# Fourteen modulation tiles folded by VectorE between later projections, and a branch input split block by block

## The diff under test

Of the 27 modulation tiles in the recurrence thirteen stay. The other fourteen are streamed one behind each of rg0 to rg7 and u0 to u5. VectorE multiplies such a tile by silu(c), adds its eight chunks to one, and TensorE sums that over the partitions with one matmul of 16 columns of ones. The sums are read in two further steps, and the `v` stage waits for the first. The halves of the split tiles may be made as far ahead as the ring of five allows. For the states, tables and output weights are loaded ahead of the inputs, and the rest of each u2 block is made between the scalings of x.

```diff
-MODB = [MODB_LATE * n // (2 * NR) for n in range(2 * NR + 1)]
+MODB_FOLD, MODB_LATE = 13, 27
+MODB = [MODB_FOLD * n // (2 * NR) for n in range(2 * NR + 1)]
+FOLDED = {f"rg{n}": MODB_FOLD + n for n in range(8)} | {f"u{n}": MODB_FOLD + 8 + n for n in range(6)}
...
+            def folded_modulation(name):                       # TensorE
+                if name in FOLDED:
+                    k = FOLDED[name]
+                    pe.wait_ge(S("mod_folded"), k - MODB_FOLD + 1)
+                    mm(mods[:, k - MODB_FOLD, :], wchunk(TILE[f"modb{k}"], 0), ones[:, 0:MS], True, True)\
+                        .then_inc(PE, 1)
             for u in range(NR):
                 project(f"rg{u}", h)
-            pe.wait_ge(S("mod_read"), KD + 1)
+                folded_modulation(f"rg{u}")
+            pe.wait_ge(S("mod_read"), KD + 2)
...
             token_major("v")
+            pe.wait_ge(S("v_read"), NB)
             for u in range(HG):
                 project(f"u{u}", h)
+                folded_modulation(f"u{u}")
...
             ve.wait_ge(S("lru_done"), 2 * NR)                  # VectorE, all scans done
...
+            def fold_modulation(name):
+                if name in FOLDED:
+                    t = TILE[f"modb{FOLDED[name]}"]
+                    tile_here(ve, t)
+                    w = slot(t, 0, D).rearrange("p (c w) -> p c w", w=P)
+                    link(TT(w, w, silu_c.unsqueeze(2).to_broadcast([P, KD, P]), ALU.mult))
+                    for half in (4 * P, 2 * P):
+                        link(TT(slot(t, 0, half), slot(t, 0, half), slot(t, half, half), ALU.add))
+                    TT(wchunk(t, 0), wchunk(t, 0), wchunk(t, 1), ALU.add).then_inc(S("mod_folded"), 1)
...
+            fold_modulation("rg0")
             for n in range(NR):
-                low_after(TILE[f"rg{n}"])
+                fold_modulation(f"rg{n + 1}")
+                low_after(TILE[f"rg{n}"], R)
+                low_of_modulation(f"rg{n}")
                 ve.wait_ge(S("rg_gelu"), n + 1)
                 link(TT(y[:, n, :], y[:, n, :], gt[:, n % 4, :], ALU.mult))
                 split(link, yr, n, y[:, n, :]).then_inc(S("yr_ready"), 1)
+            read_modulation(MODB_FOLD, MODB_FOLD + 8)
...
             for c in range(KD):
                 STT(x[:, c, :], x[:, c, :], C("gfin", c), r1, ALU.mult, ALU.mult).then_inc(S("x_normed"), 1)
                 if c % 2:
-                    low_after(TILE[f"u2_{c // 2}"])
+                    n = c // 2
+                    if n:
+                        split_u2(n - 1)
+                    low_after(TILE[f"u2_{n}"])
+            split_u2(KS - 1)
             ve.wait_ge(S("x_normed"), KD)
-            for n in range(KS):
-                ve.wait_ge(S("u2_ready"), n + 1)
-                TT(ysl[:, n, :], u2[:, n, :], ysh[:, n, :].bitcast(F32), ALU.subtract).then_inc(S("u2_split"), 1)
...
+                    for c in range(3):                         # the queue of transfers
+                        state_tables(c)
                     park_parts(0)
                     for c in range(3):
-                        state(c)
+                        state_inputs(c)
```

More of the change, by code:

```diff
@@ L61 @@
 NVEC = _at
-MA, MB = 64, 64
-MODB_LATE = 27
-MODB = [MODB_LATE * n // (2 * NR) for n in range(2 * NR + 1)]
+MA, MB, MS = 64, 64, 16
+MODB_FOLD, MODB_LATE = 13, 27
+MODB = [MODB_FOLD * n // (2 * NR) for n in range(2 * NR + 1)]
+FOLDED = {f"rg{n}": MODB_FOLD + n for n in range(8)} | {f"u{n}": MODB_FOLD + 8 + n for n in range(6)}
 KEYS_FIRST = 4
@@ L92 @@
     stage(f"rg{_u}", ["BT"], True, lambda k, u=_u: ("rg_gelu", u + 1))
+    if f"rg{_u}" in FOLDED:
+        stage(f"modb{FOLDED[f'rg{_u}']}", ["T"], False)
 for _u in range(7):
@@ L97 @@
     stage(f"u{_u}", ["BT"], True, lambda k, u=_u: ("u_gelu", u + 1))
+    if f"u{_u}" in FOLDED:
+        stage(f"modb{FOLDED[f'u{_u}']}", ["T"], False)
 stage("mix", ["B"] * (HG - 1) + ["BT"], False, lambda k: ("yg_mixed", k + 1))
@@ L353, in build @@
         modb = psum[:, 4:8, :].rearrange("p b (n r) -> p (b n) r", r=MB)
+        mods = psum[:, 6, :].rearrange("p (n r) -> p n r", r=MS)
         bw, bt = ar("bw", B + 25600, 2, 2 * P, F32R), ar("bt", B + 26112, 2, 2 * P, F32R)
@@ L498, in _, with stream_with_modulation @@
                     fetch(TILE[f"modb{k}"], io["w_modb"][k])
-            stream("rg", "w_rg", NR)
+            def stream_with_modulation(stage, name, n):
+                for u in range(n):
+                    fetch(TILE[f"{stage}{u}"], io[name][u])
+                    if f"{stage}{u}" in FOLDED:
+                        k = FOLDED[f"{stage}{u}"]
+                        fetch(TILE[f"modb{k}"], io["w_modb"][k])
+            stream_with_modulation("rg", "w_rg", NR)
             stream("v", "w_v", 8)
-            stream("u", "w_u", HG)
+            stream_with_modulation("u", "w_u", HG)
             fetch(TILE["mix"], io["w_sT"])
@@ L529, in _, with state_tables @@
             stream("u2_", "w_u2", KS)
-            def state(c):
+            def state_tables(c):
                 for k in range(2):
@@ L537, in state, with state_inputs @@
                     sp.wait_ge(S("out_done"), c - 2)
+                sp.dma_start(mapw[:, c % 3, :].bitcast(F32), maps_d[c]).then_inc(S(f"state_loaded{c % 3}"), 16)
+                sp.dma_start(statew[:, c % 3, 0:2 * T], states_d[c][:, 0:2 * T])\
+                    .then_inc(S(f"state_loaded{c % 3}"), 16)
+                sp.dma_start(outw[:, c % 3, :], io["w_ssm"][c][:, 2 * P:4 * P]).then_inc(S(f"state_loaded{c % 3}"), 16)
+            def state_inputs(c):
                 n, r = c // 4, c % 4
@@ L542, in state @@
                     sp.wait_ge(S("parts_parked0"), 32)
+                if c >= 2:
+                    sp.wait_ge(S("x_normed"), KD)
                 for k, part in enumerate((0, 1, 0)):
[L544 to L549, removed]
+                    sp.dma_start(stacked[c % 3][GC * k:GC * (k + 1), :].bitcast(F32),
+                                 parts_d[n, part, GC * r:GC * (r + 1), :]).then_inc(S(f"state_loaded{c % 3}"), 16)
             def park_parts(n):
@@ L574, in _ @@
                 if 3 <= n - 5 < NS:
-                    state(n - 5)
+                    state_tables(n - 5)
+                    state_inputs(n - 5)
                 projection(name)
@@ L1069, in high, with high_after @@
                 A(whl(e, 0, size[t])[0], slot(t, 0, size[t]), ACT.Copy).then_inc(S("high_ready"), 1)
-            def high_after(t):
-                while next_high[0] < len(WHOLE_OF) and WHOLE_OF[next_high[0]] <= t + RH:
+            def high_after(t, ahead=RH):
+                while next_high[0] < len(WHOLE_OF) and WHOLE_OF[next_high[0]] <= t + ahead:
+                    if ahead > RH and WHOLE_OF[next_high[0] - RH] > t:
+                        break
                     high(next_high[0])
@@ L1140, in _ @@
                 if n == 2 * NR - 1:
-                    high_after(TILE[f"rg0"] - 1)
+                    high_after(TILE["rg0"] - 1, R)
                 if j == 4:
@@ L1145, in _, with high_of_modulation @@
                         A(lw[:, k, :], lw[:, k, :], ACT.Sqrt).then_inc(S("root"), 1)
+            def high_of_modulation(name):
+                if name in FOLDED:
+                    high_after(TILE[f"modb{FOLDED[name]}"], R)
             act.wait_ge(S("a_ready"), 2 * NR)
@@ L1152, in _ @@
                 A(gt[:, n % 4, :], bank(b), ACT.Gelu_apprx_tanh).then_inc(S("rg_gelu"), 1)
-                high_after(TILE[f"rg{n}"])
+                high_after(TILE[f"rg{n}"], R)
+                high_of_modulation(f"rg{n}")
             for half in range(2):
                 for kg in range(4):
-                    high_after(TILE[f"v{4 * half + kg}"])
+                    high_after(TILE[f"v{4 * half + kg}"], R)
                 tile_used(act, TILE[f"v{4 * half + 3}"])
@@ L1168, in _ @@
                 A(ug[:, n, :], bank(b), ACT.Gelu_apprx_tanh).then_inc(S("u_gelu"), 1)
-                high_after(TILE[f"u{n}"])
+                high_after(TILE[f"u{n}"], R)
+                high_of_modulation(f"u{n}")
                 if n < NB:
@@ L1367, in _ @@
             high_after(TILE["f"])
-            act.wait_ge(S("f_abs"), 1)
+            act.wait_ge(S("f_dve"), 1)
             A(fl[1], fl[2], ACT.Exp, scale=-1.0).then_inc(S("f_act"), 1)
-            act.wait_ge(S("f_one"), 1)
+            act.wait_ge(S("f_dve"), 2)
             A(fl[4], fl[3], ACT.Ln).then_inc(S("f_act"), 1)
@@ L1481, in low, with low_after @@
                 TT(wl, slot(t, 0, size[t]), wh.bitcast(F32), ALU.subtract).then_inc(S("low_by_ve"), 1)
-            def low_after(t):
-                while next_low[0] < HALF[TILE["ui0"]] and WHOLE_OF[next_low[0]] <= t + RH:
+            def low_after(t, ahead=RH):
+                while next_low[0] < HALF[TILE["ui0"]] and WHOLE_OF[next_low[0]] <= t + ahead:
+                    if ahead > RH and WHOLE_OF[next_low[0] - RH] > t:
+                        break
```

(49 more changed lines are left out.)

## What the kernel has to compute

```python
m_x = (silu(c) @ w_mod + b_mod).reshape(B, 6, 1, 1024)     # w_mod: 1024 x 6144
hx = modulate(x, g_norm1, m_x[:, 0], m_x[:, 1])
px = hx @ w_in                      # columns rx, rg, u, v, gr, gg
y_lru = rglru_bidir(dwconv1d(px.rx), ..., )                # a scan forward and one backward
y_r = gelu(px.rg) * y_lru
y_g = gelu(px.u) * (w_s . rmsnorm(gelu(px.v)) + b_s)
x = x + m_x[:, 2] * ((sigmoid(px.gr)*(y_r @ w_pr) + sigmoid(px.gg)*(y_g @ w_pg)) @ w_out)
h2 = modulate(x, g_norm2, m_x[:, 3], m_x[:, 4])
x = x + m_x[:, 5] * conv_ffn(h2)
...
u = rmsnorm(x2) @ w_in_2[:, :512]   # second block: the input of the state-space branch
y = s5_branch(u, ...)               # 16 chunks of states, each with a scan over the tokens
```

## The kernel as it stood

| | us |
|---|---|
| median of 3 runs | 3250.81 (3250.69 to 3254.26) |
| the profiled execution, its own time | 3251.17 |
| its span in the trace | 3249.4 |
| TensorE matmuls busy | 3172.5 (98%) |
| VectorE busy | 2062.6 (63%) |
| ScalarE busy | 1247.7 (38%) |
| GpSimd busy | 426.1 (13%) |

### One profiled run, no edit

One profiled execution on the slowest core, in us unless ns is written; L12 is line 12 of the kernel. 1 busy time (PEld: TensorE's weight loads), 2 busy tenths in 40 slices (PEclk: granted clock), 3 DMA queues, 4 the chain that ended last, 5 costly groups with the idle time before them and its releaser, 6 DMA issues.

```text
span 3249.4 us, 37537 instructions
## 1 busy us (share of the span) xinstructions
PE 3172.5 (98%) x14084; PEld 2517.0 (77%) x14084; DVE 2062.6 (63%) x3455; ACT 1247.7 (38%) x2295; POOL 426.1 (13%) x186
## 2 busy tenths in 40 slices
PE   8999999999999989999999999999999999999999
PEld 7877778878778656767778888888888888888887
DVE  7678344367898879556645897677761455555554
ACT  4365222233223322235433335999982211111111
POOL 0000000014132000000002454333334000000000
PEclk9999999999999999999999999999999999999999
DMA  5144324332242354221122344677867555555553
GB/s 210 59 125 128 98 71 146 123 109 93 75 156 80 115 184 132 86 69 62 52 93 96 127 145 137 169 199 200 218 181 235 202 186 194 184 193 185 191 189 116
DMA packets 285845, 455.77 MB, mean 140 GB/s; under 512 B 148952, under 2 KB 156248, under 8 KB 285280
## 3 DMA queue, kind: packets, MB, share of 16 engines
q1 hardware_dynamic: 150560, 409.84, 37.9%
q10 hardware_dynamic: 135104, 43.52, 6.0%
HBM read 372.01 MB, written 81.26 MB: 139 GB/s over the span
## 4 chain that ended last, share of the span: by engine, by line
PE 88%; DVE 8%; ACT 1%; issue 1%; DMA 1%; POOL 0%; SPq 0%; ACTq 0%; DVEq 0%
PE psum L636 88%; DVE psum L1857 1%; DVE wl L1481 1%; ACT wh L1069 1%; DVE trig L1576 0%; DVE yb L1693 0%; DVE trig L1578 0%; DVE trig L1581 0%; DVE trig L1579 0%; DVE trigw L1577 0%; DVE trigw L1580 0%; DVE lb L1684 0%; DVE cs L1691 0%; DVE y L1695 0%; DVE psum L1855 0%
## 5 line engine op out<-in xcount | busy, mean ns | idle before, releaser
L636 PE MATMUL psum<-h_hi,wh 128*128 128x512 f32 x2144 | 858.9, 401 | 32.4 <-DVE h_lo L1625 13.2
L1481 DVE TENSOR_TENSOR wl<-ring,wh 128x1024 fp32r<-128x1024 f32 (+2 forms) x322 | 375.8, 1171 | 750.3 <-ACT wh L1069 749.3
L636 PE MATMUL psum<-h_hi,wl 128*128 128x512 f32 x2144 | 850.9, 397 | 0.0
L636 PE MATMUL psum<-h_lo,wh 128*128 128x512 f32 x2144 | 850.9, 397 | 0.0
L1069 ACT ACTIVATE wh<-ring 128x1024 fp32r<-128x1024 f32 (+2 forms) x492 | 504.4, 1027 | 807.5 <-PE psum L636 783.0
L2222 POOL TENSOR_TENSOR wl<-ring,wh 128x1024 fp32r<-128x1024 f32 x170 | 423.2, 2491 | 1783.8 <-ACT wh L1069 1783.8
L636 PEld LDWEIGHTS psum<-h_hi,wh 128*128 128x128 f32 x2144 | 407.5, 190 | 133.4 <-issue 40.6
L636 PEld LDWEIGHTS psum<-h_hi,wl 128*128 128x128 f32 x2144 | 406.9, 190 | 96.0
L636 PEld LDWEIGHTS psum<-h_lo,wh 128*128 128x128 f32 x2144 | 407.5, 190 | 88.4 <-issue 1.7
L636 PE MATMUL psum<-ews_hi,wh 128*128 128x512 f32 x1024 | 404.1, 395 | 0.7 <-ACT ga L1448 0.7
L636 PE MATMUL psum<-ews_hi,wl 128*128 128x512 f32 x1024 | 404.0, 395 | 0.0
(11 more groups left out here) (384 smaller groups left out, 3778.8 us busy)
## 6 DMA issues: line engine op xcount, KB each, us to landing
ring<-tables SPq DMA_DIRECT2D x256, 512.0 KB, 3.6
acts_scratch<-ga SPq DMA_DIRECT2D x128, 256.0 KB, 2.2
gates_scratch<-stage ACTq DMA_DIRECT2D x8, 4096.0 KB, 26.1
abuf<-acts_scratch SPq DMA_DIRECT2D x128, 256.0 KB, 3.8
gbuf<-gates_scratch SPq DMA_DIRECT2D x128, 256.0 KB, 4.0
ring<-w_up SPq DMA_DIRECT2D x44, 512.0 KB, 3.6
ring<-w_modb SPq DMA_DIRECT2D x32, 512.0 KB, 3.5
ring<-w_moda SPq DMA_DIRECT2D x16, 512.0 KB, 5.7
```

The costliest lines, as they stand in the source:

```text
L636: return nc.tensor.matmul(out, lhsT, rhs, start=first, stop=last, **kw)
L1481: TT(wl, slot(t, 0, size[t]), wh.bitcast(F32), ALU.subtract).then_inc(S("low_by_ve"), 1)
```

## Expected

VectorE, whose scans end the recurrence, was taken to bound it, with the first fold gating TensorE after rg0. 3250.8 + 16 - 10.5 = 3256 us, 3246 to 3265 in 8 of 10; chances 0.18 faster, 0.38 same, 0.44 slower.

## Timing with the edit

The kernel needs nearly the same time, 0.24% more.

The kernel after takes 3258.48 us (median of 14 runs, 3253.29 to 3261.22) against 3250.96 us of the kernel before on the same chip (14 runs, 3249.31 to 3255.53): ratio 1.0024, 95% interval 1.0016 to 1.0031. It is slower by a quarter of a per cent. The profiled execution has a span of 3259.4 us; with a time of 3261.22 us it is the slowest of the 14, 2.7 us above their median.

What follows compares the result with a forecast made beforehand.

Steps and rivals of the forecast that it cites:

- the fold's half: First half of the kernel: TensorE's saving, gate, short matmuls and read together cost about 15 to 16 us.
- the states' half: Second half: tables loaded early and first rest made ten microseconds sooner bring back about 10.5 us.
- the gate at the first fold: After rg0 TensorE waits for the first fold; rg1 starts near 308.5 us, two units lost, about 11 us.
- TensorE's saving: Recurrence: some 25 us off TensorE, about 11 us off VectorE's decay waits; scans end near 305.5 us.
- The cost of a fold: VectorE's four passes of 1024, 512, 256 and 128 columns, estimated at 2.7 us per fold.
- VectorE's work per `rg` unit: In the rg units: rises to about 5.75 us, close to TensorE's pace.
- The read ahead of `v`: The v stage must wait for the last product and the read of the sums, 3 us.
- the old stall: A stall of some 3 us that falls away, set against the two lost units of about 11 us.
- the short matmuls: Fourteen short matmuls add 3 us in the first half.

## Looking back

### Why the prediction was right, and where it was off

The forecast was 3256 us out of two halves that work against each other: 16 us lost by the fold, 10.5 us won at the states. Measured is 3258.48 us. With the states' half alone on the kernel before the time was 10.0 us lower, so that half came as forecast; the fold's half costs 17.5 us, counted from the runs of the kernel before that stood beside each (18.7 us by the bare medians). The main cause of the outcome is that half, and in it one wait: TensorE stands still for 25.6 us after rg0, for the first fold, which VectorE makes only when its scans are over. With the same folds placed two units later the wait was 14.2 us and the kernel some 9 us faster than the kernel after. The mechanism was right, but the total came nearer than its terms: the gate at the first fold cost half as much again as forecast, and part of that was made up by luck, as the terms below show.

- **TensorE's saving is mostly not on the path.** Forecast: 25 us off TensorE, about 11 of them off VectorE's scans. TensorE's modulation fell by 25.8 us. But the scans ended at 309.85 us, 6.7 us earlier; the forecast was 305.5. This term was mis-sized. VectorE's wait for the decay fell by 7.4 us instead of 11: by 9.4 in the first ten of the 20 units, but it grew by 2.0 in the last ten, and 25.4 us of it stayed. And 3.2 us of a new wait came in before the last scans. ScalarE makes two high halves of `rg` tiles ahead of the square roots that the scans need, and the second of these tiles had not landed. The timeline of ScalarE in the kernel after:

```profile
287.15 1.06 ACT L1100 ACTIVATE wh<-ring 128x1024 fp32r<-128x1024 f32 x1 [3.77 <-DMA ring<-w_rg]
288.22 1.28 ACT L1178 ACT_TABLE_LOAD   x1
289.52 3.77 ACT L1178 ACTIVATE lw<-lw 128x768 f32<-128x768 f32 x5
```

  On the other side two of VectorE's low halves moved behind the scans, which took 2.2 us of work from ahead of their end (138.8 instead of 141.0 us busy). With the fourteen tiles left out of the kernel before, and not folded at all, the scans ended 8.3 us and the kernel 6.4 us earlier. So the exchange had little more than that to win here without the states.
- **The first fold as a gate.** Forecast: rg1 starts near 308.5 us and two units are lost, about 11 us. The gate is there, but rg1 started at 313.50, when the kernel before began its fifth unit (313.02). Three units were lost: 3 x 5.64 = 16.9 us. The 4.3 us by which the scans ended late are most of the difference; about 1 us of them belongs to this execution, as with the same program up to there, in the kernel that reads the sums earlier, the scans ended at 308.74 us and the wait was 24.6 us.
- **The cost of a fold.** Estimated 2.7 us, measured 1.22 + 0.69 + 0.43 + 0.29 = 2.6 us. TensorE waited for no fold after the first. VectorE's work per `rg` unit was forecast at 5.75 us; where it did not wait, its folds began 5.73 us apart (329.02, 334.75 and 340.48 us).
- **The read ahead of `v`.** Forecast 3 us, measured 4.8 us; with the sums read ahead of rg8's product that wait was gone and the kernel took 4 to 5 us less than after.
- **The sum at the start of `v`.** 16.9 us for three units, 4.8 for the read and about 1.8 for eight short matmuls (an estimate: 0.23 us each, from the starts around one of them), less 3.5 for the old stall, make 20.0; the trace has 19.3 us (372.12 against 352.86). The rate of the matmuls behind each wait, below, takes and gives a few microseconds more.
- **The sum of the fold's half.** The forecast's terms as written, 11 less 3, plus 3 for the short matmuls and 3 for the read, make 14, but it went on with 15 to 16. The measured terms are 16.9, less 3.5, plus 3.2 for fourteen short matmuls (at 0.23 us each) and 4.8, which make 21.4. Behind `u` 3.0 us come back that the forecast did not have: TensorE's wait for `bw` fell from 3.6 to 0.6 us. That leaves 18.4, near the measured 17.5 to 18.7. So the gate was some 6 us too small in the forecast, and it is luck that the slip in its sum and this shrunken wait hid most of that.
- **The states.** Forecast 10.5 us because VectorE, not the transfer, would come last. The wait of 13.3 us for the transfer went, and 3.2 us of waiting for VectorE came. Against the matmuls of `u2` VectorE began the states 10.6 us earlier, and 10.0 us is the measured gain.

The Trainium skill, "PSUM — Partial Sum Buffer", section "Engine vs sequencer instructions", says that ScalarE's and VectorE's queues are strict FIFO and that matmuls start in program order. The trace agrees: behind the one short matmul that was not ready, TensorE left rg1 standing for 25.6 us, and behind a copy whose tile had not landed ScalarE left the square roots standing for 3.77 us.

### What to carry to other kernels

Before work is moved from a busy engine to one with idle time, look at which engine ends the stage: here 25.8 us less of TensorE's work were worth 6.4 us even when nothing replaced them. An exchange through another engine also makes a gate in the first one's order, and it costs from the moment when the gate's instruction is reached, so put the consumer where the producer is surely done: two units later was worth some 9 us. And a wait for a transfer can shrink without faster transfers: what doesn't depend on the last result goes ahead of it, and the first block is sent when it is made, not when all blocks are (10.0 us).

### What the runs showed that was not expected

After a wait TensorE's matmuls of 512 columns start 0.43 us apart at first and 0.23 us later. The first starts behind the wait of 25.6 us in the kernel after:

```profile
313.50 0.77 PE L656 MATMUL psum<-h_hi,wh 128*128 128x512 f32 x1
314.07 0.63 PE L656 MATMUL psum<-h_lo,wh 128*128 128x512 f32 x1
314.50 0.63 PE L656 MATMUL psum<-h_hi,wl 128*128 128x512 f32 x1
```

The granted clock there is 0.50 from 313.0 to 317.5 us, the lower of the two levels (1.2 GHz), and 1.00 (2.4 GHz) from 317.5 to 340 us; in the 32.8 us before, in which TensorE was busy for 7.3 us, it is 0.65. Behind the wait of 4.76 us ahead of `v` it is 0.52 in the first 3.5 us, so the shorter wait cost nearly as much in this way as the long one. The Trainium skill, "TensorE: Matmul & The Clock Gate", section "Wait — 56ns, not 53.3ns?", gives 426.7 ns start to start for 512 columns at the lower clock and 215.7 ns at the higher; the trace agrees with the first, and its 0.23 us is longer than the second.

The same program does this in one execution and not in another. In the profiled execution of the kernel before the stall of 3.49 us in `rg` was followed by 13 starts 0.43 us apart (322.33 to 327.6 us). In the kernel with the states' half alone, which has the same program up to there, the stall was 3.08 us and the starts were 0.23 us apart at once:

```profile
321.61 0.47 PE L644 MATMUL psum<-h_hi,wh 128*128 128x512 f32 x1 [3.08 <-DVE wl L1489]
321.91 0.39 PE L644 MATMUL psum<-h_lo,wh 128*128 128x512 f32 x1
322.15 0.39 PE L644 MATMUL psum<-h_hi,wl 128*128 128x512 f32 x1
```

There `v` began at 349.57 instead of 352.86 us. Such a difference belongs to the execution and not to the change, so 3 us between two single traces are no evidence here; the medians are.
